# Gate and up projections in 7 block products instead of 8, with the tokens in two halves

## The edit

The two FFN layers are rebuilt. The weight block of a turn (1024 x 256) is taken as 2 x 2 blocks B (512 x 128), the tokens of a half as two groups, and so the operand as 2 x 2 blocks A (group g x half of the width). Four products C = A B are formed from seven block products (Winograd's form), each of 4 x 3 = 12 matmuls. A half has two groups of 256 tokens (the last 512), or two of 260 (the first 520). All 11 turns are done for one half, then all 11 for the other, so that each weight unit is loaded and cut twice per layer.

- GpSimd forms four sums of weight blocks for each gate or up unit (four operations of 512), and issues the loads; ScalarE and VectorE cut three plain blocks (1536 elements) and the four sums (2048).
- The tokens are normalised ahead of the product now: per half, root and reciprocal, 16 scaled pieces, four sums of blocks (1024 elements, one of them on GpSimd), and seven cuts into high and low.
- Behind the products VectorE forms five sums per unit from PSUM (ScalarE copies the first product out); gate x up and the drains of the down product stay on VectorE, the high part of the hidden goes to ScalarE.
- The order on TensorE in a turn: 7 gate products, the down products of the turn before for group 0, 7 up products, the down products of the turn before for group 1. Within a product all high x high matmuls come first, then those with the low part of the weight, then those with the low part of the token.
- Gate and up products use PSUM banks 0 to 3, two of them twice (the later product accumulates onto the earlier one), the down products banks 4 to 7. The token groups of the stage after the first FFN are taken in the order 2, 1, 0.

The core of the diff (counts of semaphores for the loads, the other stages' renamed semaphores and the new tiles left out):

```diff
+R_ORDER = (2, 1, 0)
+HALF0, HALF_W = (0, NS + 512), (NS + 252, 256)
+GW = NS + 252
+KH = KC // 2
+BW = KH * P
+W_OP = (0, 4, 3, 5, 1, 6, 2)
+P_BANK = (0, 1, 2, 1, 0, 3, 2)
+P_FRESH = (True, True, True, False, False, True, False)
...
@@ GpSimd
+            def f_squares(n, h, sq_, acc_):
...
+                for k in range(1, KC):
...
+                        pool.tensor_tensor(acc_[:, 0:wide], acc_[:, 0:wide], sq_[:, k % 2, 0:wide], ALU.add).then_inc(sq_used, 1)
+            def combinations(u, r0, n0, i):
...
+                pool.wait_ge(raw_loaded[u], at(16, 16, i, r0))
+                pool.tensor_tensor(wf[:, 3, 1, :], b12, b11, ALU.subtract).then_inc(f_comb, 1)
+                pool.tensor_tensor(wf[:, 5, 1, :], b22, b12, ALU.subtract).then_inc(f_comb, 1)
...
+                pool.tensor_tensor(wf[:, 4, 1, :], b22, wf[:, 3, 1, :], ALU.subtract).then_inc(f_comb, 1)
...
+                pool.tensor_tensor(wf[:, 6, 1, :], b21, wf[:, 4, 1, :], ALU.subtract).then_inc(f_comb, 1)
+            def ffn_turn(r0, n0, i, down, up, gate, combine_gate=True):
+                wait_count(pool, f_prod, PRODS, 0, i, n0)
+                combinations(1, r0, n0, i)
...
+                    load(i, 2, r0, down)
...
+                    pool.wait_ge(f_prod, at(PRODS, 7, i, n0))
+                    combinations(0, r0 + 1, n0 + 1, i)
...
@@ ScalarE
+            def ffn_turn(h, r0, n0, i, first=False, final=False, between=None, behind=None):
+                if not first:
+                    act.wait_ge(f_down, at(DOWNS, 0, i, n0))
+                    hidden_hi(h, n0 - 1, i, 1, 1, 1)
+                    hidden_hi(h, n0 - 1, i, 2, 0, 1)
+                    cut_down(2, r0 - 1, i)
+                snapshot(h, n0, i, 0)
...
+                cut_plain(1, r0, i)
+                cut_combined(1, n0, i)
+                for x in range(4):
+                    gate_silu(h, n0, i, x)
...
+                if not final:
+                    cut_plain(0, r0 + 1, i)
+                    cut_combined(0, n0 + 1, i)
+                if not first:
+                    snapshot(h, n0, i, 1)
...
+                hidden_hi(h, n0, i, 0, 0, 0)
+                hidden_hi(h, n0, i, 3, 1, 0)
...
@@ TensorE
-            def ffn_turn(i, j0, u0, n=None, n_next=None):
...
-                for x, t in enumerate(T_ORDER):
-                    for f in range(2):
-                        for s in (s0, s1):
...
-                            tokens_moving(s, f, t, bank_free(j, i, FFN_J), (n * TG + x) * KC if n and f == 0 and s == s0 else None)\
-                                .then_inc(job_done, 1)
...
+            def product(h, r0, n0, i, u, q, a_base=None, j0=0):
+                width = HALF_W[h]
+                out = ps[:, P_BANK[q], 0:width]
...
+                if q == 3:
+                    pe.wait_ge(f_post, at(POSTS, U2[u], i, n0))
+                if q == 4:
+                    pe.wait_ge(f_act, at(ACTS, P1[u], i, n0))
...
+                if q == 6:
+                    pe.wait_ge(f_post, at(POSTS, C22[u], i, n0))
+                wv = w_ops[u]
+                parts = a_parts(h, q)
+                for n, (a, b) in enumerate(((0, 0), (1, 0), (0, 1))):
...
+                    for kc in range(KH):
+                        mm = pe.matmul(out, wv[:, W_OP[q], a, kc * P:(kc + 1) * P], parts[b][:, kc, :], start=(P_FRESH[q] and kc == 0 and n == 0),
+                                       stop=(kc == KH - 1 and n == 2), skip_group_check=True)
+                mm.then_inc(f_prod, 1)
+            def downs(h, r0, n0, i, g, slot):
...
+                for d in range(KC):
+                    b = 4 + d % 4
+                    pe.wait_ge(f_drain, at(DOWNS, DOWNS + KC * g + d - 3, i, n0))
...
+                    passes(ps[:, b, 0:width], wv, [[x_[:, k, g, 0:width] for x_ in (hidH, hidL)] for k in range(2)]).then_inc(f_down, 1)
+            def ffn_turn(h, r0, n0, i, first=False, between=None, a_base=None, j0=0):
+                products(h, r0, n0, i, 0, a_base, j0)
+                if not first:
+                    downs(h, r0 - 1, n0 - 1, i, 0, 2)
...
+                products(h, r0, n0, i, 1)
+                if not first:
+                    downs(h, r0 - 1, n0 - 1, i, 1, 2)
...
@@ VectorE
+            def scaled(n, h, part, rr_):
...
+                for k in range(KH):
...
+                    mult = stt(out=dst[:, k, :], in0=xT[:, kc, group(h, g)], scalar=gains[:, n, kc:kc + 1], in1=rr_[:, g, 0:width],
+                               op0=ALU.mult, op1=ALU.mult)
...
+            def a_lo(n, h, q):
...
+                dve.wait_ge(h_hi, parts_before(e) + q + 1)
+                if q == 1:
+                    dve.wait_ge(f_prep, PREPS * e + SUM4)
...
+            def ffn_turn(h, r0, n0, i, first=False, final=False):
+                if not first:
+                    hidden_lo(h, n0 - 1, i, 3, 1, 1, 1)
+                    hidden_lo(h, n0 - 1, i, 4, 2, 0, 1)
+                middle2(h, n0, i, 0)
+                if not first:
+                    cut_down(2, r0 - 1, i)
+                middle3(h, n0, i, 0)
+                c22(h, n0, i, 0)
+                cut_plain(1, n0, i)
+                c21(h, n0, i, 0)
+                cut_combined(1, r0, i)
+                c12(h, n0, i, 0)
+                if not first:
+                    f_drains(h, n0 - 1, i, 0, range(KC))
+                if not final and not first:
+                    cut_plain(0, n0 + 1, i)
+                middle2(h, n0, i, 1)
...
+                    cut_combined(0, r0 + 1, i)
+                middle3(h, n0, i, 1)
+                c22(h, n0, i, 1)
+                gated(h, n0, i, 0)
+                gated(h, n0, i, 1)
+                c21(h, n0, i, 1)
+                gated(h, n0, i, 2)
+                hidden_lo(h, n0, i, 1, 0, 0, 0)
+                c12(h, n0, i, 1)
+                gated(h, n0, i, 3)
+                if not first:
+                    f_drains(h, n0 - 1, i, 1, range(2))
+                hidden_lo(h, n0, i, 2, 3, 1, 0)
+                if not first:
+                    f_drains(h, n0 - 1, i, 1, range(2, KC))
+            def ffn(n, j0):
...
+                for d in range(3):
+                    out_drain(j0, last + d)
+                reciprocal(n, 1, 0, rr1)
+                scaled(n, 1, 0, rr1)
...
+                for q in range(1, 7):
+                    a_lo(n, 1, q)
+                ffn_half(1, r0, n0)
+                reciprocal(n, 0, 0, rr2)
+                scaled(n, 0, 0, rr2)
+                f_drains(1, n0, FG - 1, 0, range(3))
...
+                for q in range(1, 7):
+                    a_lo(n, 0, q)
+                ffn_half(0, r1, n1, True)
```

More of the change, by code:

```diff
@@ L101, in drain, with group, at @@
     return i * (per // NB) + (j // NB + 2)
+def group(h, g):
+    c0 = HALF0[h] + g * HALF_W[h]
+    return slice(c0, c0 + HALF_W[h])
+def at(per, c, i, n0):
+    return i * per + (n0 * per + c)
 def residues(a):
@@ L149, in r_stored, with xr_pieces @@
     return h * (16 * r_stores_to(27, b)) + 16 * (r_stores_to(n, b) + 1)
+def xr_pieces(k):
+    return sum(4 if m == 0 else 1 for m in M_ORDER[k::3])
 def tile_columns(m):
@@ L373, in x_final, with sum_bank, ffn_turn0, ffn_round @@
             eng.wait_ge(x_loaded[x], 16)
[L374 to L379, removed]
-        else:
-            j += J_RO + (RH - 1) * RO_J
-        eng.wait_ge(drained[j % NB], drain(j))
+        elif x == 0:
+            eng.wait_ge(f_drain, at(DOWNS, DOWNS, FG, 0))
+        else:
+            eng.wait_ge(f_drain, at(DOWNS, DOWNS + KC + k + 1, TURNS - 1, 0))
     def tok(t):
         return slice(t * TS, (t + 1) * TS)
[L387 to L392, removed]
+    def sum_bank(x):
+        return 6 + x % 2
+    def ffn_turn0(n):
+        return 0 if n == 1 else TURNS
+    def ffn_round(n):
+        return (U_FFN0 if n == 1 else U_FFN1) // SLOTS
+    def squares_before(e):
+        return KC * e if e < 2 else KC * (e + TG)
+    def sums_before(e):
+        return e if e < 2 else e + TG
+    def roots_before(e):
+        return 2 * e if e < 2 else 2 * e + TG
+    def parts_before(e):
+        return TG * KC + 7 * e if e < 2 else 2 * TG * KC + 7 * e
+    def stat(n, h):
+        return (n - 1) + (1 - h)
+    def a_parts(h, q):
+        n = KH * HALF_W[h]
+        tiles = (aH[:, q, 0:n], aL[:, q, 0:n]) if q < 6 else (s4H[:, 0:n], s4L[:, 0:n])
+        return [x_.rearrange("p (k t) -> p k t", k=KH) for x_ in tiles]
+    def a_sum(h, q):
+        n = KH * HALF_W[h]
+        tile = aF[:, q, 0:n] if q < 6 else s4F[:, 0:n]
+        return tile.rearrange("p (k t) -> p k t", k=KH)
+    def a_11(h):
+        return aHF[:, 2, 0:KH * HALF_W[h]].rearrange("p (k t) -> p k t", k=KH)
+    def wait_count(eng, sem_, per, c, i, n0):
+        v = at(per, c, i, n0)
+        if not (isinstance(v, int) and v <= 0):
+            eng.wait_ge(sem_, v)
     with nc.Block() as block:
@@ new lines, in ffn @@
+            def ffn(n, j0, last):
+                r0, n0 = ffn_round(n), ffn_turn0(n)
+                r1, n1 = r0 + FG, n0 + FG
```

(116 more changed lines are left out.)

553 lines of the change are left out of this document (363 added, 190 removed).

## What the kernel has to compute

```python
def rmsnorm(x, g): ...            # x / sqrt(mean(x*x) + eps) * g
def swiglu(h, w_gate, w_up, w_down):
    return (jax.nn.silu(h @ w_gate) * (h @ w_up)) @ w_down
for i in range(DEPTH):            # DEPTH = 2: a dilated attention, then a retention mixer
    ...
    xp = xp + yp
    xs = xs + ys
    xp = xp + swiglu(rmsnorm(xp, ffn_norm[i]), f_w_gate[i], f_w_up[i], f_w_down[i])
    xs = xs + swiglu(rmsnorm(xs, ffn_norm[i]), f_w_gate[i], f_w_up[i], f_w_down[i])
```

## Baseline

| | |
|---|---|
| time, median of 3 runs (lowest to highest) | 3178.45 us (3177.24 to 3179.78) |
| span of the profiled execution | 3174.5 us |
| TensorE busy | 3091.1 us (97%) |
| VectorE busy | 1573.0 us (50%) |
| ScalarE busy | 871.7 us (27%) |
| GpSimd busy | 202.8 us (6%) |
| read from and written to HBM | 255.16 MB, 101.76 MB |
| 1096 to 1162 us, inside the first FFN | TensorE 66.00 us, VectorE 31.15 us, ScalarE 8.09 us, GpSimd 1.59 us; granted clock 1.00 |

### One profiled run, no edit

One profiled execution on the slowest core, in us unless ns is written; L12 is line 12 of the kernel. 1 busy time (PEld: TensorE's weight loads), 2 busy tenths in 40 slices (PEclk: granted clock), 3 DMA queues, 4 the chain that ended last, 5 costly groups with the idle time before them and its releaser, 6 DMA issues.

```text
span 3174.5 us, 51614 instructions
## 1 busy us (share of the span) xinstructions
PE 3091.1 (97%) x20426; PEld 2890.9 (91%) x20426; DVE 1573.0 (50%) x3331; ACT 871.7 (27%) x2230; POOL 202.8 (6%) x271
## 2 busy tenths in 40 slices
PE   9999999689999999999999999999999999999999
PEld 7877878669999999999899998888889999999999
DVE  6574737557444454448131322366766454444454
ACT  6343436643111111114222121433444111111110
POOL 0000001012000000003000000011112000000000
PEclk9999999989999999999999999999999999999999
DMA  6222256567111111111313232567661111111111
GB/s 232 92 91 101 74 182 194 159 255 275 61 40 40 40 57 49 53 40 41 116 59 128 83 101 96 181 218 227 207 219 54 40 53 53 53 40 40 40 40 53
DMA packets 152985, 331.18 MB, mean 104 GB/s; under 512 B 18736, under 2 KB 72144, under 8 KB 136904
## 3 DMA queue, kind: packets, MB, share of 16 engines
q1 hardware_dynamic: 134984, 200.20, 18.9%
q0 software_dynamic: 17856, 128.98, 11.8%
HBM read 255.16 MB, written 101.76 MB: 112 GB/s over the span
## 4 chain that ended last, share of the span: by engine, by line
PE 87%; DVE 4%; DMA 4%; SPq 2%; ACT 2%; issue 1%; DVEq 0%; ACTq 0%
PE ps L1065 64%; PE ps L1087 17%; PE ps L1205 1%; DMA ret_s<-zS 1%; DMA chunk<-g_cols 1%; PE ps L1078 1%; PE ps L1388 1%; PE ps L1166 1%; DMA cb<-acc_rows 1%; PE ps L1184 1%; SPq L508 1%; PE ps L1383 0%; ACT sc L839 0%; DVE sc L1554 0%; DVE hL L1443 0%
## 5 line engine op out<-in xcount | busy, mean ns | idle before, releaser
L1065 PE MATMUL ps<-hH,wH 128*128 128x344 f32 x2880 | 921.0, 320 | 2.8 <-issue 2.1
L1065 PE MATMUL ps<-hH,wL 128*128 128x344 f32 x2880 | 919.0, 319 | 0.0
L1065 PE MATMUL ps<-hL,wH 128*128 128x344 f32 x2880 | 918.3, 319 | 0.0
L1065 PEld LDWEIGHTS ps<-hH,wH 128*128 128x128 f32 x2880 | 541.8, 188 | 4.9 <-issue 3.5
L1065 PEld LDWEIGHTS ps<-hH,wL 128*128 128x128 f32 x2880 | 541.0, 188 | 0.0
L1065 PEld LDWEIGHTS ps<-hL,wH 128*128 128x128 f32 x2880 | 540.0, 187 | 0.7
L1437 DVE TENSOR_TENSOR wL<-raw,wH 128x2048 fp32r<-128x2048 f32 x121 | 278.7, 2303 | 337.3 <-ACT wH L740 337.1
L740 ACT ACTIVATE wH<-raw 128x2048 fp32r<-128x2048 f32 x122 | 231.2, 1910 | 745.2 <-PE ps L1065 661.0
L1065 PE MATMUL ps<-hidH,wH 128*128 128x344 f32 x1056 | 339.1, 321 | 0.0
L1065 PE MATMUL ps<-hidH,wL 128*128 128x344 f32 x1056 | 338.2, 320 | 0.0
L1065 PE MATMUL ps<-hidL,wH 128*128 128x344 f32 x1056 | 338.1, 320 | 0.0
(11 more groups left out here) (199 smaller groups left out, 3689.1 us busy)
## 6 DMA issues: line engine op xcount, KB each, us to landing
raw<-in_w POOLq DMA_DIRECT2D x122, 1024.0 KB, 5.2
qkv_rows<-ot SPq DMA_DIRECT2D x72, 256.0 KB, 2.0
zS<-in_state_in SPq DMA_DIRECT2D x32, 512.0 KB, 4.6
ret_s<-zS SPq DMA_DIRECT2D x32, 512.0 KB, 5.4
kv_s<-in_cache SPq DMA_DIRECT2D x2, 8160.0 KB
qkv<-qkv_rows SPq DMA_DIRECT2D x48, 256.0 KB, 4.1
g_cols<-rw SPq DMA_DIRECT2D x48, 172.0 KB, 2.8
v_rows<-rw SPq DMA_DIRECT2D x32, 256.0 KB, 2.1
```

The source lines that it names most:

```text
L1065: mm = pe.matmul(out, lhs[k][a], rhs[k][b], start=(k == 0 and q == 0), stop=(k == n - 1 and q == 2))
```

## Timing with the edit

Run time went up by 2.3%.

| | before | after |
|---|---|---|
| time, median | 3178.44 us | 3249.93 us (3248.41 to 3251.54) |
| ratio, 95% interval | | 1.0226 (1.0211 to 1.024) |
| profiled execution: span (its own time) | 3174.5 us | 3249.8 us (3251.54) |
| mean granted TensorE clock | 0.991 | 0.967 |
| VectorE, ScalarE, GpSimd busy | 1573.0, 871.7, 202.8 us | 2032.4, 1212.0, 766.7 us |

The account below looks back on a forecast made before the run. TensorE was taken to bound the two feed-forward layers. From 3178 us, 122 us saved and 61 us added (13 waits, 40 half starts, 8 hand-over) gave 3117 us, range 3075 to 3175; faster 0.81, slower 0.16.

Parts of the forecast that it names:

- the steady turn: FFN loops: a turn's matmuls fall from 67.8 us to 62.3 us, removing about 122 us over 22 turns.
- 0.3 us of waiting in each half turn: FFN loops: product 4 waits for a small VectorE sum behind a long cut; 13 us over 44 half turns.
- 24.7 us of VectorE work: FFN loops: VectorE's cuts and small operations take 24.7 us and fit in a half turn of 31.2 us.
- a way to the other side: Half turns: VectorE and GpSimd slow each other, 2 us lost in each of 44, near 3190 us; slower overall 0.16.
- some 20 us of VectorE work, against about 11 us of matmuls that can cover it, 10 us lost, 40 us in all: Four half starts: scaled tokens and their sums are needed before the second product, costing 10 us each, 40 us in all.
- 8 us for handing over to the next stage: Hand-over from the FFN to the next stage: 8 us added.

## Looking back

### Why the prediction was wrong

**The main cause.** The kernel became 71.5 us slower because at the start of each half of the tokens, four times in all, TensorE waits for work that other engines must do first. These starts take 46 and 47 us too long at the first halves and 32 us at each second half, 158 us in all, against 109 us that the steady turns gained. TensorE was idle for 34 of the 81.71 us at the first half of the first layer, and for 23 of the 94.98 us around the second one. With the starts lightened (the second half's operand blocks, the second turns' gate sums and the first half's low cuts left out) the kernel took 3161.08 us, 0.5% less than the kernel before, though TensorE had no less work than in the changed kernel.

**Right: the steady turn.** The prediction took 117.0 and 118.8 ns for matmuls of 256 and 260 columns from the distances at 344 and 512 columns; 118.4 and 119.7 ns were measured, and two half turns took 62.86 us where 62.3 were forecast. It also allowed 0.3 us of waiting in each half turn; there is none in the loops, TensorE was busy in 31.27 of 31.27 us. The gain of 109 us equals the forecast 122 less the 13 allowed for waits, but by chance: the matmuls were slower by as much as had been allowed for waits that did not come.

**Right in the loop, wrong at the starts: VectorE and GpSimd side by side.** 24.7 us of VectorE work were forecast for a half turn, 24.47 measured. The prediction also named a way to the other side: VectorE and GpSimd slow each other until VectorE no longer fits in the turn. In the loop that did not happen; some 1.3 of the 24.47 us are VectorE operations drawn out beside GpSimd, and they end within its slack. At the starts, where the prediction put nothing for it, it did happen, and on TensorE's path. In the timeline of the changed kernel (start us, us, engine, line, operation), first twice in the start of the first half, then in the loop:

```profile
736.55 6.42 DVE L2058 SCALAR_TENSOR_TENSOR aF<-xT,gains,aHF 128x256 f32<-128x256 f32 x4
...
738.44 1.45 POOL L548 TENSOR_TENSOR w_up_f<-raw 128x512 f32<-128x512 f32 x1
...
787.21 4.04 DVE L2151 TENSOR_TENSOR hidL<-ut,hidH 128x256 fp32r<-128x256 f32 x1 [11.79 <-ACT hidH L1119]
...
787.26 1.27 POOL L548 TENSOR_TENSOR w_up_f<-raw 128x512 f32<-128x512 f32 x1
...
865.11 2.28 DVE L2097 TENSOR_TENSOR w_up<-w_up_f,w_up 128x2048 fp32r<-128x2048 f32 x1
...
866.31 2.23 POOL L548 TENSOR_TENSOR w_gate_f<-raw 128x512 f32<-128x512 f32 x1 [3.29 <-PE ps L1596]
868.51 1.30 POOL L549 TENSOR_TENSOR w_gate_f<-raw 128x512 f32<-128x512 f32 x1
```

Four scaled pieces of the operand took 6.42 us on VectorE while GpSimd worked through its sum of blocks and its additions for the weights; the four before them took 1.67 us. A low part of the hidden took 4.04 us instead of 0.42 while three GpSimd additions ran. The other way round, in the loop, GpSimd's first addition began inside a VectorE cut and took 2.23 us, the next one 1.30 us, and the cut kept its 2.28 us. The Trainium skill, page "GPSIMD Engine Reference", section "1. Specifications", says that GpSimd shares its SBUF interfaces with VectorE and contends with VectorE instructions that have two SBUF inputs; this trace agrees (2.23 against 1.30 us on GpSimd, 4.04 against 0.42 us on VectorE), and shows that either engine can bear the delay. On the chain of waits these delays come to an estimated 9 us at each first half (4.7 for the scaled pieces, 0.6 for a block sum, 3.6 for the hidden part) and 5 us at each second half (1.2 for a scaled piece, 4.1 for four low cuts): some 28 of the 158 us. No run left out the GpSimd additions that do this, so what they cost in the end is not shown.

**Wrong: "some 20 us of VectorE work, against about 11 us of matmuls that can cover it, 10 us lost, 40 us in all".** This is the step that failed: the price of the four half starts. 40 us were forecast and 158 measured, a factor of four. That the operand's preparation holds up TensorE was right, but its size was wrong: at the first half of the first layer product 4 began 25.3 us after product 1, where the 36 matmuls between take 4.3, so 21 us were lost there and not 10. The other 25 us of that start lie behind product 4: some 17 us of waits at the end of two chains for which the prediction had no term, and some 8 us of slower matmuls behind the pauses. In detail:

- The count stopped at the second product, and the pieces that it named come to some 16 us at its own rates. But product 4 waits for a small sum that stands behind all six low cuts in VectorE's order, so the whole chain counts: from 718.7 us to 752.5 us, 34 us, with two reciprocals of 1.7 us, the cut of the first gate sums (2.3 us), the low cuts (some 8 us) and the delay beside GpSimd (some 5 us) added. With the low cuts alone left out the kernel took 3219.34 us, 30.6 us less: 6 to 7 us at each first half and 11 us at each second one went.
- The first turn was priced as a steady one. In a steady turn 48 down products stand between gate and up and 48 more behind up; in a first turn there are none yet, and the chain for the next gate's sums (GpSimd 7.6 us, ScalarE's cut 1.9 us, VectorE's cut 2.3 us) has only the up products, 10 us, to hide behind. With these sums left out it took 3225.61 us, 24.3 us less.
- The squares and additions for the second half were placed in the first turn of the first half, on ScalarE in front of the hidden parts. They alternate through two buffers for 16 us, and the third gate product of the second turn waits 11 us, until the squares are done and the hidden parts behind them. With the squares cut short it took 3229.81 us, 20.1 us less.

At the second halves the same preparation competes with VectorE's drains of the last down products; with all of the second half's preparation left out, its squares included, the kernel took 3200.18 us, 49.8 us less, although its token groups of 258 cost some 18 us in the loops.

**Wrong in a smaller way: 8 us for handing over to the next stage.** The gain of 109 us and the loss of 158 us at the starts leave 26 us of the 75.3 us between the profiled executions. Most of it lies at the first layer's FFN: in front of it the output products now wait 7.5 us for the sum of squares, behind it TensorE waits 11.1 us for the next stage's low parts. No run took these apart.

**Not the main cause: the clock and the traffic.** The granted clock fell to 0.50 (the 1.2 GHz level) while TensorE stood still in the starts, and products behind a pause were slower: 48 matmuls took 8.50 us where the steady rate gives 5.7. But with constant matmuls filling the pauses of the first halves the clock stayed at 1.00, the first layer's start kept its 81.71 us, and the kernel took 3245.32 us, 4.6 us less. For the second halves this was not tried; there TensorE was busy for 71.6 us where the steady rate gives 62.9, so slow matmuls are an estimated 9 of the 32 us at most. The weights are now read twice (69 MB more); the start took 81.71 us at a DMA share of 0.58 and 82.89 us at 0.15.

What stays open: the share of each remaining piece in the lightened kernel, whose starts are still 26, 22, 8.5 and 7 us too long; how much would come back if GpSimd's additions did not run beside VectorE's preparation; and whether another order of the same work at the starts would bring the full kernel below the one before; no run tried it.

### What to carry to other kernels

A change that saves work in the loop by splitting the loop in two pays the pipeline's start again for each part. Price a start separately: follow every engine's order up to the first instruction that TensorE cannot pass, count the whole chain on it, and ask which work that covers latencies in a steady turn (here the down products) is not there yet in the first. Ask also which operations run side by side there that do not in the loop. Eight per cent fewer columns in a turn were worth 109 us; four starts of 11 turns each could afford 27 us each and cost 39 on the average.

### What the runs showed of the hardware that was not expected

- Matmuls of 258 columns are slower than matmuls of 260: 10.14 us for 84 (120.7 ns) against 10.07 us (119.9 ns); 256 columns take 9.98 us (118.8 ns). Which property of the width does this was not tried.
- GpSimd additions and VectorE operations with two SBUF operands draw each other out. A GpSimd addition that began inside a VectorE cut took 2.23 instead of 1.30 us, while the cut kept its 2.28 us; over the run the first addition of a gate unit took 2196 ns on the average, the same one of an up unit 1293 ns. VectorE was drawn out in its turn: scaled pieces of 128x256 took 1.48 to 2.20 us instead of 0.48, low cuts of 128x1040 2.10 to 2.33 us instead of 1.23. VectorE's 704 drains, which have one operand in PSUM, took 406 to 430 ns throughout, though most ran beside GpSimd's additions.
- A clock of 1.00 instead of 0.71 through a stretch of 82 us, bought with constant matmuls in the pauses, left its length at 81.71 us. Two of the products behind them began 1.7 and 2.9 us later; in the kernel without them a slower product could end in the next wait all the same (TensorE still waited 2.3 us before product 4).
